# Silu on ScalarE in the expert pass, and two low-part splits in other places

**Profiler page.** One profiled execution on the slowest core, in us unless ns is written; L12 is line 12 of the kernel. 1 busy time (PEld: TensorE's weight loads), 2 busy tenths in 40 slices (PEclk: granted clock), 3 DMA queues, 4 the chain that ended last, 5 costly groups with the idle time before them and its releaser, 6 DMA issues. The chain is left out here.

```text
span 2483.1 us, 33210 instructions
## 1 busy us (share of the span) xinstructions
PE 2175.5 (88%) x9490; PEld 1690.6 (68%) x9491; DVE 1815.5 (73%) x1829; ACT 1296.5 (52%) x1248; POOL 451.4 (18%) x374
## 2 busy tenths in 40 slices
PE   5888888777499999999899999989999999999980
PEld 2755455656377877787778778768877777788770
DVE  4544221657498889778987898788889888988895
ACT  2333412322466566655656665665565665655661
POOL 1000000113312131211311311221131222111313
PEclk8998889885599999999999999999999999999995
DMA  7222113327598899987997997999799898977997
GB/s 258 86 68 68 60 68 111 100 96 266 187 326 288 268 314 349 301 263 257 346 321 257 304 361 243 306 342 332 253 307 354 287 336 289 315 261 252 312 358 266
DMA packets 321005, 629.08 MB, mean 253 GB/s; under 512 B 26132, under 2 KB 37140, under 8 KB 320968
## 3 DMA queue, kind: packets, MB, share of 16 engines
q1 hardware_dynamic: 303128, 577.37, 67.3%
q0 software_dynamic: 15520, 47.01, 7.9%
q10 hardware_dynamic: 2320, 4.21, 0.5%
HBM read 587.16 MB, written 41.37 MB: 253 GB/s over the span
## 5 line engine op out<-in xcount | busy, mean ns | idle before, releaser
L1588 DVE TENSOR_TENSOR wlo<-rawB,whi 128x2048 fp32r<-128x2048 f32 x216 | 492.0, 2287 | 135.2 <-ACT whi L1037 135.1
L1588 DVE TENSOR_TENSOR wlo<-rawA,whi 128x2048 fp32r<-128x2048 f32 x219 | 498.8, 2287 | 87.2 <-ACT whi L1037 87.1
L2039 PE MATMUL bank<-whi,xTh 128*128 128x512 f32 x1152 | 460.5, 400 | 18.1 <-DVE wlo L1588 9.0
L1037 ACT ACTIVATE whi<-rawA 128x2048 fp32r<-128x2048 f32 x219 | 415.4, 1910 | 103.4 <-PE bank L2037 85.3
L1037 ACT ACTIVATE whi<-rawB 128x2048 fp32r<-128x2048 f32 x216 | 409.0, 1913 | 115.1 <-ACTq L1127 35.0
L2041 PE MATMUL bank<-whi,xTl 128*128 128x512 f32 x1152 | 453.2, 393 | 0.0
L2040 PE MATMUL bank<-wlo,xTh 128*128 128x512 f32 x1152 | 451.8, 392 | 0.0
L453 POOL DMA_INDIRECT acc_d<-y_sb,idx_s x52 | 98.0, 1885 | 1251.3 <-ACT y_sb L1168 1167.5
L2039 PE MATMUL bank<-whi,HTh 128*128 128x512 f32 x576 | 238.7, 414 | 42.0 <-DVE HTl L1670 42.0
L2039 PEld LDWEIGHTS bank<-whi,xTh 128*128 128x128 f32 x1152 | 217.3, 189 | 74.5 <-DVE wlo L1588 13.2
L2041 PEld LDWEIGHTS bank<-whi,xTl 128*128 128x128 f32 x1152 | 217.2, 189 | 50.2
(11 more groups left out here) (289 smaller groups left out, 3242.2 us busy)
## 6 DMA issues: line engine op xcount, KB each, us to landing
rawA<-in_expert_w_dram SPq DMA_DIRECT2D x219, 1024.0 KB, 7.7
rawB<-in_expert_w_dram SPq DMA_DIRECT2D x219, 1024.0 KB, 8.5
b1s<-in_expert_b_dram SPq DMA_DIRECT2D x148, 256.0 KB, 7.2
rawA<-in_w_ada_dram SPq DMA_DIRECT2D x24, 1024.0 KB, 5.8
rawA<-in_w_in_dram SPq DMA_DIRECT2D x8, 512.0 KB, 5.7
rawA<-in_w_out_dram SPq DMA_DIRECT2D x4, 1024.0 KB, 5.7
T<-in_x_dram SPq DMA_DIRECT2D x16, 256.0 KB, 2.9
x_d<-T SPq DMA_DIRECT2D x16, 256.0 KB, 2.0
```

The costliest lines, as they stand in the source:

```text
L1037: A(unit_hi(v), src, ACT.Copy).then_inc(e_hi, 1)
L1588: V.tensor_tensor(unit_lo(v), (rawA if v % 6 < 3 else rawB)[:, v % 3, :], unit_hi(v).bitcast(f32), ALU.subtract).then_inc(e_lo, 1)
L2039: mm(dst, ah[:, k0 + k, :], wh, start=first, stop=False)
```

**Starting point.**

| | us |
|---|---|
| time, median of 3 runs | 2488.49 (2487.08 to 2489.29) |
| the profiled execution | 2485.07 |
| its span | 2483.1 |
| PE (TensorE) busy | 2175.5 (88%) |
| DVE busy | 1815.5 (73%) |
| ACT (ScalarE) busy | 1296.5 (52%) |

**Task.**

```python
def clamped_swiglu_expert(xb, w1, b1, w2, b2):
    hgu = xb @ w1 + b1
    g, u = jnp.split(hgu, 2, axis=-1)
    g = jnp.minimum(g, SWIGLU_LIMIT)                       # 7.0
    u = jnp.clip(u, -SWIGLU_LIMIT, SWIGLU_LIMIT)
    return ((u + 1.0) * (g * jax.nn.sigmoid(SWIGLU_ALPHA * g))) @ w2 + b2   # alpha 1.702
# moe_ffn: each token's row is gathered for its 4 experts, the results are scaled
# by the router's softmax weight and added up
```

**Change tried.** ScalarE computes Silu(alpha g) into `th` in place of Tanh(alpha g / 2). DVE's multiplication of g by (1 + th) goes, with its semaphore, and H is (u + 1) th; the factor that the weights of the router carry goes from 0.5 to 1/alpha. The high and low parts of the first transposed hidden tile are made at v = 6 (ScalarE: ahead of the Silu; DVE: behind the second gate chunk's clamp) and not at v = 7. DVE makes the low part of unit 10 at v = 8, behind the second H, and unit 11's right after it. One small Silu runs ahead of the loop.

```diff
@@ -344,7 +344,7 @@
         e_g = sem("e_g")
         e_u = sem("e_u")
         e_th = sem("e_th")
-        e_gs = sem("e_gs")
+        e_tiny = sem("e_tiny")
         e_H = sem("e_H")
         e_htp = sem("e_htp")
         e_hth = sem("e_hth")
@@ -1116,12 +1116,25 @@
             act.sem_inc(e_fold, 6)
             x_hi(0, 0)
             x_hi(0, 1)
+            A(tiny[:, 1:2], mhalf[:, 0:1], ACT.Silu).then_inc(e_tiny, 1)
 
             def body(p, nb):
                 nbn = act.value_load(pass_tab[0:1, 1, ds(p + 1, 1)], min_val=0, max_val=2)
                 inc = 3 - nb
                 at = lambda i, blk: 2 * i + (blk + 1) * inc
                 blocks = range(nb)
+
+                def hidden_high(i):
+
+                    act.wait_ge(e_htp, 4 * p + at(i, 0))
+                    A(HTh[:, 4 * i:4 * i + 4, :], bk[6][:, :].rearrange("p (k s) -> p k s", s=P),
+                      ACT.Copy).then_inc(e_hth, inc)
+                    if nb == 2:
+                        act.wait_ge(e_htp, 4 * p + at(i, 1))
+                        A(HTb[:, 4 * i:4 * i + 4, 0:HB],
+                          bk[7][:, 256 * i:256 * i + 256].rearrange("p (k s) -> p k s", s=HB),
+                          ACT.Copy).then_inc(e_hth, inc)
+
                 if nb == 1:
                     act.wait_ge(e_fold, 6 * p + 6)
                     act.sem_inc(e_fold, 6)
@@ -1131,22 +1144,16 @@
                         fold_up(p, n, 2 * (n % 2) + 1, e_main, 8 * p + 2 * n + 2)
                     if v in (2, 6):
                         hi(p, v + 3)
+                        if v == 6:
+                            hidden_high(0)
                         i = (v - 2) // 4
                         for blk in blocks:
                             n = rows_of(blk)
                             act.wait_ge(e_g, 4 * p + at(i, blk))
-                            A(th[0:n, blk, :], g_sb[0:n, blk, :], ACT.Tanh, scale=ALPHA / 2).then_inc(e_th, inc)
+                            A(th[0:n, blk, :], g_sb[0:n, blk, :], ACT.Silu, scale=ALPHA).then_inc(e_th, inc)
                         continue
-                    if v in (7, 9):
-                        i = 0 if v == 7 else 1
-                        act.wait_ge(e_htp, 4 * p + at(i, 0))
-                        A(HTh[:, 4 * i:4 * i + 4, :], bk[6][:, :].rearrange("p (k s) -> p k s", s=P),
-                          ACT.Copy).then_inc(e_hth, inc)
-                        if nb == 2:
-                            act.wait_ge(e_htp, 4 * p + at(i, 1))
-                            A(HTb[:, 4 * i:4 * i + 4, 0:HB],
-                              bk[7][:, 256 * i:256 * i + 256].rearrange("p (k s) -> p k s", s=HB),
-                              ACT.Copy).then_inc(e_hth, inc)
+                    if v == 9:
+                        hidden_high(1)
                     if v == 8:
                         x_hi(p + 1, 0)
                     if v == 11:
@@ -1181,6 +1188,7 @@
                             body(p, 2)
                         with act.If(nb == 1):
                             body(p, 1)
+            act.wait_ge(e_tiny, 1)
             A(tiny[:, 1:2], mhalf[:, 0:1], ACT.Copy).then_inc(e_end, 1)
 
 
@@ -1525,7 +1533,7 @@
                 link(V.reciprocal(rsm[:, two], sm[:, two]))
                 link(V.tensor_tensor(w4[:, two, :], w4[:, two, :], rsm[:, two].rearrange("p (t a) -> p t a", a=1)
                                      .to_broadcast([P, 2, TOPK]), ALU.mult))
-                V.tensor_scalar(pair[:, n, 1].bitcast(f32), flat4(w4), 0.5, None, ALU.mult)
+                V.tensor_scalar(pair[:, n, 1].bitcast(f32), flat4(w4), 1.0 / ALPHA, None, ALU.mult)
                 V.scalar_tensor_tensor(loci[:, n], flat4(i8f), float(2 * PER), loci[:, n], ALU.mult, ALU.add)\
                  .then_inc(s_loc, 1)
                 if j:
@@ -1635,6 +1643,18 @@
                     V.tensor_tensor(y_sb[0:HB, 1, BANK * ch:BANK * ch + BANK], bk[2 * ch + 1][0:HB, :],
                                     fold[:, ch, :], ALU.add).then_inc(e_fsum, 1)
 
+                def hidden_low(i):
+
+                    dve.wait_ge(e_hth, 4 * p + at(i, 0))
+                    V.tensor_tensor(HTl[:, 4 * i:4 * i + 4, :], bk[6][:, :].rearrange("p (k s) -> p k s", s=P),
+                                    HTh[:, 4 * i:4 * i + 4, :].bitcast(f32), ALU.subtract).then_inc(e_htl, inc)
+                    if nb == 2:
+                        dve.wait_ge(e_hth, 4 * p + at(i, 1))
+                        V.tensor_tensor(HTb[:, 4 * i:4 * i + 4, HB:P],
+                                        bk[7][:, 256 * i:256 * i + 256].rearrange("p (k s) -> p k s", s=HB),
+                                        HTb[:, 4 * i:4 * i + 4, 0:HB].bitcast(f32), ALU.subtract)\
+                            .then_inc(e_htl, inc)
+
                 if nb == 1:
                     dve.wait_ge(e_fsum, 6 * p + 6)
                     dve.sem_inc(e_fsum, 6)
@@ -1647,12 +1667,6 @@
                             bias(2 * i, blk)
                             g = g_sb[0:rows_of(blk), blk, :]
                             V.tensor_scalar(g, g, LIMIT, None, ALU.min).then_inc(e_g, inc)
-                    if v in (3, 7):
-                        for blk in blocks:
-                            n = rows_of(blk)
-                            dve.wait_ge(e_th, 4 * p + at(i, blk))
-                            V.scalar_tensor_tensor(g_sb[0:n, blk, :], th[0:n, blk, :], 1.0, g_sb[0:n, blk, :],
-                                                   ALU.add, ALU.mult).then_inc(e_gs, inc)
                     if v in (4, 8):
                         i -= 1
                         for blk in blocks:
@@ -1661,20 +1675,11 @@
                             V.tensor_scalar(u_sb[0:n, blk, :], u_sb[0:n, blk, :], LIMIT, -LIMIT, ALU.min,
                                             ALU.max).then_inc(e_u, inc)
                             dve.wait_ge(e_u, 4 * p + at(i, blk))
-                            dve.wait_ge(e_gs, 4 * p + at(i, blk))
-                            V.scalar_tensor_tensor(u_sb[0:n, blk, :], u_sb[0:n, blk, :], 1.0, g_sb[0:n, blk, :],
+                            dve.wait_ge(e_th, 4 * p + at(i, blk))
+                            V.scalar_tensor_tensor(u_sb[0:n, blk, :], u_sb[0:n, blk, :], 1.0, th[0:n, blk, :],
                                                    ALU.add, ALU.mult).then_inc(e_H, inc)
-                    if v in (7, 9):
-                        i = 0 if v == 7 else 1
-                        dve.wait_ge(e_hth, 4 * p + at(i, 0))
-                        V.tensor_tensor(HTl[:, 4 * i:4 * i + 4, :], bk[6][:, :].rearrange("p (k s) -> p k s", s=P),
-                                        HTh[:, 4 * i:4 * i + 4, :].bitcast(f32), ALU.subtract).then_inc(e_htl, inc)
-                        if nb == 2:
-                            dve.wait_ge(e_hth, 4 * p + at(i, 1))
-                            V.tensor_tensor(HTb[:, 4 * i:4 * i + 4, HB:P],
-                                            bk[7][:, 256 * i:256 * i + 256].rearrange("p (k s) -> p k s", s=HB),
-                                            HTb[:, 4 * i:4 * i + 4, 0:HB].bitcast(f32), ALU.subtract)\
-                                .then_inc(e_htl, inc)
+                    if v in (6, 9):
+                        hidden_low(0 if v == 6 else 1)
                     if v == 10:
                         x_lo(p + 1, 0)
                     if v == 11:
@@ -1685,6 +1690,10 @@
                         with dve.If(nbn < 2):
                             dve.wait_ge(e_xtl, 4 * p + 6)
                             dve.sem_inc(e_xtl, 2)
+                    if v == 7:
+                        continue
+                    if v == 8:
+                        lo(p, 10)
                     lo(p, v + 3)
                 if nb == 2:
                     y_sum(1)
```

**Outcome.** Run time went down by 0.89%.

| | before | after |
|---|---|---|
| time, median | 2487.78 us (4 runs, 2485.14 to 2489.29) | 2465.66 us (4 runs, 2462.59 to 2467.75) |
| ratio | | 0.9911, 95% interval 0.9894 to 0.9928 |
| span of the profiled execution | 2483.1 us | 2463.8 us |
| DVE busy | 1815.5 us | 1755.1 us |
| mean granted TensorE clock | 0.936 | 0.942 |

The account below looks back on a forecast made before the run. The prediction took the weight transfers to hold back the gain in one-block passes: half of 24 us, 12 us, plus 1 us from TensorE's waits in two-block passes. 2488.5 - 13 gave 2475.5 us, range 2458 to 2489.

Parts of the forecast that it names:

- The two-block passes hide the work taken from DVE: In the two-block pass TensorE is busy 58.60 of 58.60 us, so the DVE work removed there is hidden.
- The 1 us added for shorter TensorE waits: Two-block passes: 1 us gained from TensorE's waits, with low parts of unit 10 and the hidden tile made in new places.
- In one-block passes DVE works without a gap, and two products of 0.60 us are worth 1.2 us per pass: DVE works 37.2 us of a 39 us one-block pass; two products fewer save about 1.2 us, 24 us over 20 passes.
- Silu costs what Tanh costs, and its table is loaded once: Silu replaces a Tanh of 625 ns one for one, with a like time and one table load.
- The transfers of the weights eat half of the gain; a pass can't go under 37.8 us: One-block passes: DMA share already 1.01 to 1.04; 39 us could shrink to 37.8 at most, so 12 of 24 us count.
- Unit 10's low part behind the second H gives TensorE its transposes 2.3 us earlier: Unit 10's low part moves behind the second hidden product, so TensorE gets its transposes 2.3 us earlier.
- The way to the other side: DVE idles until unit 7's product; TensorE waits 1 us more per one-block pass, transfers eat the gain: 2508 us; slower 0.09.

**Why the prediction was right, and which of its steps missed.**

The main cause: a one-block pass (one that has no second block of rows) is set by a loop through DVE, TensorE and ScalarE, and the change shortens it, from 39.92 to 38.93 us in the mean of 19. That is 18.7 of the 19.3 us by which the two profiled executions differ; the medians, 2487.8 and 2465.7 us, differ by 22.1. It takes both parts. With Silu alone, the moves undone, the kernel's ratio to the kernel before was 0.9971; with the moves alone, Tanh and DVE's product kept, it was 0.9960; with both 0.9911.

Some words for what follows. The weights of a pass come in 12 units; units 8 to 11 multiply the hidden values H. H is made and transposed in two halves, and `HTl` is the low part of a transposed half. "First passes" are the six one-block passes behind a two-block one that agree closely; they went from 38.65 to 39.06 us to 37.63 to 37.67 us.

In the loop DVE works up to the second `HTl`; that releases TensorE for the last units, whose end lets ScalarE write out the results and round the next pass's weights, and these release DVE. It can be read from two stretches of DVE's timeline in first passes at full TensorE clock: from the first gate bias to the second `HTl`, and from there to the next pass.

| | to the second `HTl` | from there to the next pass | pass |
|---|---|---|---|
| kernel before | 23.32 us | 15.34 us | 38.66 us |
| Silu alone | 23.05 us | 15.34 us | 38.38 us |
| the moves alone | 23.32 us | 15.08 us | 38.40 us |
| Silu and the early first split | 22.57 us | 15.34 us | 37.91 us |
| the full change | 22.56 us | 15.07 us | 37.64 us |

So of 1.02 us, the missing products give 0.27 us, the early split of the first half lets them give 0.48 us more, and unit 10's low part behind the second H gives 0.27 us.

- *The two-block passes hide the work taken from DVE.* Right: 59.83 and 59.81 us in the mean, before and after, 0.4 us over all 16. The 1 us added for shorter TensorE waits in them was too much.
- *In one-block passes DVE works without a gap, and two products of 0.60 us are worth 1.2 us per pass.* Right as to place, too high as to size, and the reading was not quite right: DVE waited 0.78 us for ScalarE behind the second `HTl`. The first product's place turned into a wait of 0.37 us for the high part of unit 6, and what Silu adds to the moves is 0.76 us per first pass (38.40 to 37.64 us) and 10.9 us over the 35 passes whose lengths the traces give.
- *Silu costs what Tanh costs, and its table is loaded once.* Right: 628 and 625 ns. The trace after has one table load that the trace before has not, 1283 ns long, for the small Silu ahead of the loop, and none inside the passes: `L1119 ACT ACT_TABLE_LOAD x1 | 1.3, 1283 | 0.0`. The Trainium skill, "ScalarE: Activation LUTs", under "Step-by-step: what each stage is for", says that throughput per element does not depend on the function; these rows agree.
- *The transfers of the weights eat half of the gain; a pass can't go under 37.8 us.* This step failed. With half the bytes per unit, the change was worth 23.3 us in the passes against 19.2 us with all of them: about a sixth was lost, by one execution of each, and by the times of those two kernels (2473.5 and 2453.0 us, single runs) nothing. The busiest slice's 361 GB/s, from which the 37.8 us came, was no limit either: cut from gate bias to gate bias, a first pass of the kernel before already drew 364 GB/s, and a pass of a kernel with Silu and the early split ran at 368 GB/s. A DMA share of 1.02 in a first pass did not mean that the pass waited for its transfers: with half the bytes the share was 0.74 and the pass still took 37.64 us. Only the last passes of a row of one-block ones wait: one of them took 43.33 us with full loads and 38.75 us with half.
- *Unit 10's low part behind the second H gives TensorE its transposes 2.3 us earlier.* Right in kind, priced far too low: with the early first split it was given 1 us, and that for two-block passes. Both moves together, without Silu, made the 35 passes 8.3 us shorter. With unit 10's low part alone put back at its old place, Silu and the early first split kept, the kernel took 2487.4 us, a ratio of 1.0013: the whole gain was gone. TensorE then waits 2.6 us for the second H, and in 12 of 20 one-block passes its granted clock falls behind the wait (0.96 in the mean of such a pass, 1.00 in one without): matmuls at 0.43 us in place of 0.23, and 39.48 us per first pass in place of 37.91. Eight useless matmuls in the wait brought the same kernel to 2470.6 us, a ratio of 0.9957. So the clock made over half of that loss, 11.7 of 18.0 us by the traces; the rest is the longer loop.
- *The way to the other side* was that DVE, idle until unit 7 is done, would keep TensorE waiting 1 us more. The wait moved instead: from 1.99 us in front of unit 8 to 1.68 us in front of unit 10.

That the forecast of 13 us came out near 22 is partly luck. It counted 12 us for the products, half of 24, on account of the transfers; beside the moves they were worth 10.9 us, but because DVE now waits for ScalarE, not for transfers. What made the forecast too small is the term for the moves: 1 us, where they measured 8.3 us by the traces and 0.4% by the times.

The clock had a smaller part in the gain itself: before, 8 one-block passes had slow matmuls, after the change 2. In the kernel before a fall costs a first pass 0.3 to 0.4 us only (39.00 to 39.06 against 38.65 to 38.67 us), since the slow matmuls fill a wait of 1.02 us for the second H that is there anyway. The Trainium skill, "TensorE: Matmul & The Clock Gate", under "What's actually happening", knows two levels, 1.2 and 2.4 GHz, the lower one where the engine was idle; start to start the traces show 0.43 and 0.23 us for the same 512 columns, nearly two to one, which agrees.

What stays open: why the clock falls behind a wait in one pass and not in the next, whose rows agree within 0.05 us up to there; why the seventh pass behind a two-block one is 0.9 us longer than the six; and how the 22.1 us share out over executions, as the counts of falls are those of one profiled execution per kernel.

**What to carry to other kernels.**

Where a loop goes through several engines, find the row of work that ends in the release of the next engine, and order it so that what the next engine waits for comes first and what it needs later comes behind; here that order and the removed work were worth 0.4% and 0.3% alone and 0.9% together. Before a DMA share of 1.0 is taken as a limit, look for waits on the transfers in the very pass. And keep TensorE's waits short or filled: one of 2.6 us cost up to 1.6 us more behind it.

**What the runs showed of the hardware that was not expected.**

- In the traces of all eight kernels, every stretch of slow matmuls (128x512 at 0.43 us in place of 0.23) inside the expert passes, the start of the first pass apart, stood behind a wait of TensorE of 1.87 to 4.3 us and began 0.4 to 1.8 us after it; mostly it was seven or so matmuls. Waits as long were also followed by none: in the kernel with Silu and the early split, 19 of the 20 one-block passes had a wait of 2.6 us or more, and 12 of them had slow matmuls behind it. The kernel with the moves alone, whose longest wait for DVE in these passes was 1.8 us, had none.
- Work that nobody reads made a kernel faster: 2470.6 us with eight extra matmuls per one-block pass, 2487.4 us without.
- The 16 DMA engines, at a share of 1.01 to 1.04, moved 341 GB/s in one pass and 368 in another; the share didn't tell which pass waited for its weights. At 0.74 and 215 GB/s, with half the bytes, a pass of 37.64 us stayed at 37.64 us.
